# 64x64 products of a WKV-7 recurrence: from two array quadrants to four, with the inverse's factors regrouped

## The edit

For heads j = 2 and 3 some results are written to the other partition half. Each product names `at` (whether its inputs of those heads lie on the swapped half) and `to` (whether its output does). The loop order becomes j, j+2 side by side, so that four successive products use the four combinations of input half and output half; heads 0, 1 and heads 2, 3 write to different PSUM banks. Swapped results are used by later products on the half where they lie, and come back in another product. The six PSUM banks become three pairs of two with six result slots of 256 columns in each bank of the pair.

```diff
-        def product(bank, lhs, rhs, step):
-
-            for j, t, h in each():
-                mm = pe.matmul(self.bank[bank][h, j, t], lhs[h, j, t], rhs[h, j, t], start=True, stop=True)
+        def each():
+
+            for a in range(PAIRED):
+                for c in range(chunks):
+                    for j in (a, a + PAIRED):
+                        for half in range(2):
+                            yield j, slice(c * C, (c + 1) * C), half
+
+        def way(j, half, at, to):
+
+            far = j >= PAIRED
+            return HEADS[half ^ (far and at)], HEADS[half ^ (far and to)]
...
+        def product(slot, lhs, rhs, step, at, to):
+
+            for j, t, half in each():
+                h, o = way(j, half, at, to)
+                mm = pe.matmul(self.place(slot, j, t)[o], lhs[h, j, t], rhs[h, j, t], start=True, stop=True)
             done(mm, step)
```

`turned` (transposes by a product with an identity), `grams` (64 weights columns, 128 moving) and `chunk` (the serial part) are changed in the same way. `place` picks the bank pair:

```diff
+    def place(self, slot, j, t):
+
+        pair, s = slot
+        return self.two[pair][:, (j // PAIRED) * 512 + s * 256 + (j % PAIRED) * T:][:, t]
```

The factors are regrouped: sums such as X2 + X1 were adds on VectorE after a product, now a factor gets the identity added first (`with_one`) and the next product takes the sum in. The chain has the same number of products; `Lk*Vp` is made once per turn (step LV), not as a term of RH in each chunk, and `KR*S` of the output is a step of its own (rS) that ScalarE copies and VectorE adds at the end:

```diff
-        v.wait(pe, "L2", turn)
-        g.wait(pe, "X1", turn)
-        product(3, R[4], R[5], "X2")
-        a.wait(pe, "N2", turn)
-        product(2, R[3], R[4], "L4")
-        a.wait(pe, "L4", turn)
-        v.wait(pe, "X2", turn)
-        product(5, R[1], R[0], "X3")
...
+        a.wait(pe, "N2", turn)
+        v.wait(pe, "L2", turn)
+        product(A0, R[3], R[4], "L4", 1, 0)
+        v.wait(pe, "IL2", turn)
+        g.wait(pe, "X1", turn)
+        product(C0, R[1], R[5], "X2", 1, 0)
+        a.wait(pe, "Kt", turn)
+        a.wait(pe, "X2", turn)
+        v.wait(pe, "IL4", turn)
+        product(B0, R[4], R[0], "X3", 0, 1)
...
-            chunk(1, c, [(self.KR[:, 0], self.S), (self.Lk, self.Vp)], ("RH", c))
-            a.wait(pe, ("RH", c), turn)
-            chunk(2, c, [(R[3], self.RH)], ("R2", c))
+            chunk(B0, c, [(self.KR[:, 0], self.S)], ("RH", c), 0, 1)
+            v.wait(pe, ("RH", c), turn)
+            chunk(B1, c, [(R[3], self.RH)], ("R2", c), 1, 0)
             a.wait(pe, ("R2", c), turn)
             v.wait(pe, "Q3", turn)
-            chunk(3, c, [(R[0], self.R2)], ("SA", c))
+            chunk(A1, c, [(R[0], self.R2)], ("SA", c), 0, 1)
+            chunk(B0, c, [(self.KR[:, 1], self.S)], ("rS", c), 0, 0)
             a.wait(pe, ("SA", c), turn)
-            chunk(4, c, [(self.KR[:, 1], self.S), (self.Mb, self.SA), (self.Mk, self.Vp)], ("O", c))
-            chunk(5, c, [(self.KB[:, 0], self.Vp), (self.KB[:, 1], self.SA)], ("S", c))
+            chunk(C0, c, [(self.Mb, self.SA), (self.Mk, self.Vp)], ("O", c), 1, 0)
+            chunk(C1, c, [(self.KB[:, 0], self.Vp), (self.KB[:, 1], self.SA)], ("S", c), 1, 0)
```

The portions of projection products between the steps are divided anew, with the same total:

```diff
-FILL_AT = {"g": 30, "kn": 40, "bon": 45, "KtT": 8, "BtT": 8, "L4": 7, "X3": 8, "yt": 7, "Y2": 7, "Y4T": 7,
-           ("RH", 0): 3, ("R2", 0): 3, ("SA", 0): 4, ("S", 0): 3, ("RH", 1): 4, ("R2", 1): 4, ("SA", 1): 4, ("S", 1): 48}
+FILL_AT = {"g": 26, "kn": 36, "bon": 40, "gk": 9, "KtT": 8, "L4": 3, "X2": 8, "BtT": 5, "LV": 3, "Y2": 8, "Y4T": 5, "Q2": 8,
+           ("RH", 0): 5, ("R2", 0): 5, ("rS", 0): 3, ("S", 0): 10, ("RH", 1): 5, ("R2", 1): 5, ("rS", 1): 3, ("S", 1): 50, "OT": 4}
```

More of the change, by code:

```diff
@@ L663 @@
 DVE_STEPS = ["one", "ssm", "z0", "z1", "sig"] + per_chunk("scan") + ["t1", "t2", "k2", "kkn", "b", "rho", "kap", "bh", "kh", "bv",
-             "Nd", "Mb", "Ld", "Lk", "Mk", "Lo", "L2", "X2", "X3", "y", "Y2", "Q2", "Q3"] + per_chunk("Sa", "S") + [
-             "sum", "mean", "oc", "var", "varm", "on", "yg", "yb", "yv", "yr"]
-ACT_STEPS = ["tz", "W", "Wi", "g", "Vp", "Kt", "N2", "Bt", "L4", "yt", "Y2T", "Y4T"] + per_chunk("RH", "R2", "SA") + ["osq"]
+             "Nd", "Mb", "Ld", "Lo", "Lk", "Mk", "L2", "IL2", "IL4", "X3", "y", "Y2", "IY2T", "IY4T", "Q3"] + per_chunk("RH", "Sa", "S") + [
+             "o", "sum", "mean", "oc", "var", "varm", "on", "yg", "yb", "yv", "yr"]
+ACT_STEPS = ["tz", "W", "Wi", "g", "N2", "Vp", "Kt", "X2", "yt", "Bt", "Y2T", "LV", "Q2"] + per_chunk("R2", "SA", "Oa") + ["osq"]
 POOL_STEPS = ["rr", "kn", "rk", "X1", "Q1", "rstd"]
-PE_STEPS = ["ss", "V", "wa", "g", "kn", "bon", "gb", "gl", "gk", "KtT", "N2", "L2", "BtT", "X2", "L4", "X3", "y", "yt",
-            "Y2T", "Y2", "Q2", "Y4T", "Q3"] + per_chunk("RH", "R2", "SA", "O", "S") + ["OT"]
-FILL_AT = {"g": 30, "kn": 40, "bon": 45, "KtT": 8, "BtT": 8, "L4": 7, "X3": 8, "yt": 7, "Y2": 7, "Y4T": 7,
-           ("RH", 0): 3, ("R2", 0): 3, ("SA", 0): 4, ("S", 0): 3, ("RH", 1): 4, ("R2", 1): 4, ("SA", 1): 4, ("S", 1): 48}
+PE_STEPS = ["ss", "wa", "g", "kn", "bon", "gb", "gl", "gk", "N2", "L2", "V", "KtT", "L4", "X2", "X3", "BtT", "y", "yt",
+            "LV", "Y2T", "Y2", "Y4T", "Q2", "Q3"] + per_chunk("RH", "R2", "SA", "rS", "O", "S") + ["OT"]
+FILL_AT = {"g": 26, "kn": 36, "bon": 40, "gk": 9, "KtT": 8, "L4": 3, "X2": 8, "BtT": 5, "LV": 3, "Y2": 8, "Y4T": 5, "Q2": 8,
+           ("RH", 0): 5, ("R2", 0): 5, ("rS", 0): 3, ("S", 0): 10, ("RH", 1): 5, ("R2", 1): 5, ("rS", 1): 3, ("S", 1): 50, "OT": 4}
 BLOCK = 3 * KD
@@ L676 @@
 HEADS = (slice(0, 64), slice(64, 128))
+PAIRED = NP // 2
+A0, A1, B0, B1, C0, C1 = ((pair, s) for pair in range(3) for s in range(2))
 SAMPLE_FILL = 180
 EARLY = ["E0", "E1", "E2", "E3"]
-ACT_PLACES = EARLY + ["KtT", "N2", "BtT", "L4", "yt", "Y2T", "Y4T"] + per_chunk("RH", "R2", "SA") + ["END"]
+ACT_PLACES = EARLY + ["N2", "KtT", "X2", "yt", "Y2T", "Q2"] + per_chunk("R2", "SA", "rS") + ["END"]
 LO_EARLY, LO_MIDDLE, LO_LATE = "early", "middle", "late"
@@ L699, in __init__ @@
                         self.his.setdefault((c, place), []).append(nxt)
-                        late = ACT_PLACES.index(place) > ACT_PLACES.index("L4")
+                        late = ACT_PLACES.index(place) > ACT_PLACES.index("X2")
                         lo = (c + 1, LO_EARLY) if place == "END" else (c, LO_LATE if late else LO_MIDDLE)
@@ L722, in blocks, with halves, rows_of, bcm2 @@
         return self.passes(c, place) // BLOCK
+def halves(ap):
+    return ap.rearrange("p (w a) t -> p w a t", w=2)
+def rows_of(ap):
+    return ap.rearrange("p (w a) (c t) -> p w (a c) t", w=2, t=C)
+def bcm2(ap, w, m):
+    return ap.unsqueeze(1).unsqueeze(1).broadcast_to([ap.shape[0], w, m, ap.shape[1]])
 def tile_turn(n):
@@ L751, in __init__ @@
         self.sq, self.L, self.rk, self.t, self.b = R[1], R[2], R[3], R[4], R[5]
-        self.RH, self.R2, self.SA, self.osq = R[1], R[2], R[4], R[3]
+        self.RH, self.R2, self.SA, self.osq, self.Oa = R[1], R[2], R[4], R[3], R[5]
         self.Wi = self.Vp = self.z[:, 0:NP, :]
@@ L757, in __init__ @@
         self.bv = self.W[:, :, 0:C]
-        self.two = [ctx.enter_context(nc.psum_tensor(f"wkv_two{j}", [P, 1024], F32)) for j in range(2)]
-        one = [ctx.enter_context(nc.psum_tensor(f"wkv_ps{j}", [P, 512], F32)) for j in range(2)]
-        banks = [self.two[j // 2][:, (j % 2) * 512:(j % 2 + 1) * 512] for j in range(4)] + [t[:, :] for t in one]
+        self.two = [ctx.enter_context(nc.psum_tensor(f"wkv_two{j}", [P, 1024], F32)) for j in range(3)]
+        banks = [self.two[j // 2][:, (j % 2) * 512:(j % 2 + 1) * 512] for j in range(6)]
         self.raw_bank = banks
@@ L764, in __init__ @@
         self.both = [t[:, 0:NP * T * 2].rearrange("p (a w t) -> p a w t", w=2, t=C) for t in self.two]
+        self.slot = [[t[:, :].rearrange("p (w s n) -> p w s n", w=2, s=2)[:, :, s, :] for s in range(2)] for t in self.two]
         self.rows_loaded = ctx.enter_context(nc.semaphore("rows_loaded"))
@@ L773, in __init__, with out, out_chunk @@
         self.pe_s = Steps(ctx, nc, "wkv_pe", PE_STEPS)
+    def place(self, slot, j, t):
+        pair, s = slot
+        return self.two[pair][:, (j // PAIRED) * 512 + s * 256 + (j % PAIRED) * T:][:, t]
+    def out(self, slot):
+        return self.slot[slot[0]][slot[1]].rearrange("p w (a t) -> p w a t", t=C)
+    def out_chunk(self, slot, c):
+        return self.slot[slot[0]][slot[1]].rearrange("p w (a t) -> p w a t", t=T)[:, :, :, c * C:(c + 1) * C]
     def cv(self, name, n):
@@ L780, in sync_rows @@
         self.dve_s.wait(sp, "bv", turn - 1)
+        self.pe_s.wait(sp, "V", turn - 1)
         sp.dma_start(self.xs[:, :, 0:n], self.k.proj[0:R_PROJ, cols].rearrange("(r p) t -> p r t", p=P)).then_inc(self.rows_loaded, 16)
@@ L792, in pool_front @@
         f.wait(pool, "kk", turn)
-        self.pe_s.wait(pool, "Y4T", turn - 1)
-        self.act_s.wait(pool, ("RH", CH - 1), turn - 1)
         self.pe_s.wait(pool, ("R2", CH - 1), turn - 1)
@@ L834, in vector_turn @@
         p.wait(dve, "ss", turn)
-        op(dve.tensor_scalar(k.knorm[0:T, :], self.raw_bank[3][0:T, 0:NH], 1e-24, None, ALU.max), "ssm")
+        op(dve.tensor_scalar(k.knorm[0:T, :], self.raw_bank[5][0:T, 0:NH], 1e-24, None, ALU.max), "ssm")
         p.wait(dve, "wa", turn)
@@ L873, in vector_turn, with masked, with_one, copy @@
         tt(self.bv, split(self.bank[4]), split(self.xs[:, 8:12, :]), ALU.mult, "bv")
+        def masked(out, slot, mask, name):
```

(196 more changed lines are left out.)

## What the kernel has to compute

```python
sa = jnp.einsum("bhvk,bhk->bhv", S, kk_t)
S = (S * w_t[:, :, None, :]
     - sa[..., None] * (kk_t * a_t)[:, :, None, :]
     + v_t[..., None] * k_t[:, :, None, :])
o_t = jnp.einsum("bhvk,bhk->bhv", S, r_t)
```

## Baseline

| | before |
|---|---|
| time, median of 3 | 4198.7 us |
| profiled execution: its own time, span | 4194.6 us, 4192.9 us |
| TensorE matmul busy | 3870.2 us, 92% of the span |
| VectorE, ScalarE, GpSimd busy | 1764.8, 1155.0, 415.9 us |
| recurrence, from its first to its last turn's first step | 541.4 to 1830.1 us |
| mean granted TensorE clock | 0.96 |

### Profiler output for the unedited kernel

The page is one execution under the profiler, slowest core; times in us unless marked ns, Lnnn a source line. Parts: engine busy times, 40 slices in busy tenths (PEclk is TensorE's granted clock), DMA queues, the critical chain, the costliest instruction groups (busy, mean ns, idle before and its releaser), DMA issues. The chain is left out here.

```text
span 4192.9 us, 77282 instructions
## 1 busy us (share of the span) xinstructions
PE 3870.2 (92%) x32984; PEld 3301.1 (79%) x32984; DVE 1764.8 (42%) x3060; ACT 1155.0 (28%) x1942; POOL 415.9 (10%) x317
## 2 busy tenths in 40 slices
PE   6699989999999999974996999599999999999998
PEld 2399978888888888862665999477778888888886
DVE  2633333333333333323885333343544455454443
ACT  2311112222222212211664121222333333243332
POOL 1310111111111211110000000000010110001001
PEclk9899999999999999986997999799999999999999
DMA  6622211111111111115004333323234333433332
GB/s 205 209 68 69 71 57 56 44 46 59 49 46 58 49 46 59 35 29 188 19 19 143 122 108 98 87 81 106 81 91 137 96 96 106 121 95 96 115 97 70
DMA packets 491794, 359.16 MB, mean 86 GB/s; under 512 B 25025, under 2 KB 477273, under 8 KB 490465
## 3 DMA queue, kind: packets, MB, share of 16 engines
q1 hardware_dynamic: 443456, 295.24, 23.7%
q10 hardware_dynamic: 48032, 59.46, 4.0%
HBM read 273.30 MB, written 81.34 MB: 85 GB/s over the span
## 5 line engine op out<-in xcount | busy, mean ns | idle before, releaser
L544 PE MATMUL proj_ps<-h_hi,w_hi 128*128 128x416 f32 x1680 | 603.5, 359 | 17.5 <-POOL w_lo L529 17.4
L544 PE MATMUL proj_ps<-h_hi,w_lo 128*128 128x416 f32 x1680 | 600.8, 358 | 0.0
L544 PE MATMUL proj_ps<-h_lo,w_hi 128*128 128x416 f32 x1680 | 598.8, 356 | 0.0
L1678 PE MATMUL ff_ps<-h_hi,ff_hi 128*128 128x512 f32 x1024 | 407.2, 398 | 21.0 <-DVE ff_lo L2182 21.0
L1678 PE MATMUL ff_ps<-hidden_hi,ff_hi 128*128 128x512 f32 x1024 | 403.7, 394 | 1.8 <-DVE ff_lo L2182 1.8
L1678 PE MATMUL ff_ps<-h_hi,ff_lo 128*128 128x512 f32 x1024 | 400.6, 391 | 0.0
L1678 PE MATMUL ff_ps<-h_lo,ff_hi 128*128 128x512 f32 x1024 | 400.6, 391 | 0.0
L1678 PE MATMUL ff_ps<-hidden_lo,ff_hi 128*128 128x512 f32 x1024 | 399.3, 390 | 0.0
L1678 PE MATMUL ff_ps<-hidden_hi,ff_lo 128*128 128x512 f32 x1024 | 398.8, 389 | 0.0
L2069 ACT ACTIVATE ff_hi<-ff_raw 128x1024 fp32r<-128x1024 f32 x256 | 270.5, 1057 | 395.3 <-PE ff_ps L1678 389.2
L2182 DVE TENSOR_TENSOR ff_lo<-ff_raw,ff_hi 128x1024 fp32r<-128x1024 f32 x256 | 316.5, 1237 | 122.7 <-ACT ff_hi L2069 122.5
(11 more groups left out here) (313 smaller groups left out, 6004.4 us busy)
## 6 DMA issues: line engine op xcount, KB each, us to landing
ff_raw<-in_w_ff SPq DMA_DIRECT2D x256, 512.0 KB, 4.0
keep_proj<-proj_out ACTq DMA_DIRECT2D x140, 208.0 KB, 1.9
ada_w<-in_w_ada SPq DMA_DIRECT2D x24, 1024.0 KB, 5.9
w_raw<-in_w_in SPq DMA_DIRECT2D x42, 512.0 KB, 3.8
gates<-keep_proj SPq DMA_DIRECT2D x80, 208.0 KB, 2.5
keep_proj<-proj_out SPq DMA_DIRECT2D x70, 208.0 KB, 1.9
rows_mixed<-keep_proj SPq DMA_DIRECT2D x16, 896.0 KB, 5.4
x_then_x<-keep_xT SPq DMA_DIRECT2D x40, 208.0 KB, 2.5
```

The costliest lines, as they stand in the source:

```text
L544: mm = pe.matmul(self.ps[u][:, 0:BW], w[:, par, kk, :], a[:, kk, cols], start=(kk == 0 and j == 0), stop=(kk == KD - 1 and j == 2))
L1678: mm = pe.matmul(out, w(i), x(kt), start=(first and i == 0 and j == 0), stop=(last and i == n - 1 and j == 2))
```

## A guess before measuring

TensorE was taken as the limit in the recurrence; 12.9 us a turn over about 16.5 turns gives 213 us at best, less 30 to 35 us for waits: 4198.7 - 180 = about 4019 us, predicted 4020, range 3970 to 4125.

## Measured

Change in run time: -4.5%.

The changed kernel takes 4008.7 us (median of 4 runs, 4002.28 to 4009.66), against 4198.0 us before in the same sessions: 0.9547 of it, 95% interval 0.953 to 0.9563. That is 189 us off. The prediction was 4020 us, 3970 to 4125.

A forecast was written before the change was run, and what follows sets the result against it.

The forecast's parts named there:

- the limit: In the recurrence TensorE sets the pace, busy 196.05 of 200 us, so what the small products give up comes off the end.
- the rate of four: In the recurrence's small products, two at a time become four, as input halves and column halves overlap; 0.5 us a step.
- the number of steps that gain: In each turn, all 26 steps' worth gain 0.43 us each and two grams 0.85 us each: 12.9 us a turn.
- the waits: In each turn, smaller portions and shorter steps uncover waits for evacuations: 2 us a turn, 30 to 35 us back.
- The rival: In the small products, weight loads or issue hold the rate at two, regrouping adds 2 us a turn: 4230 us; slower 0.07.
- the sum: Over about 16.5 turns of the recurrence, 213 us at best less 30 to 35 us of waits: 180 us off.

## Looking back

### Why the prediction was right, and where two of its terms were wrong

**The main cause.** The 64x64 products of the recurrence run on four quadrants of the array at once where they ran on two. TensorE sets the pace there (196 of 200 us busy before, 198 after), so nearly each microsecond that they give up comes off the end. A step of 16 such products (32 matmul records) goes from 0.93 to 0.47 us between starts, and a gram, the step with 128 moving columns, from 1.75 to 0.92 us. In both kernels records of 64 moving columns start in groups that are 0.058 us apart; a group has two records before and, in a step that uses four quadrants, four after. With every product put back on its own half and all the rest of the change kept, the kernel took 4170.4 us, against 4008.7 us for the change and 4198.0 us before. 162 of the 189 us are the four quadrants.

**What was right: the limit, and the rate of four.** The forecast put together three readings of the trace before. The first is that two quadrants that differ in both halves run together. There two records start 0.007 us apart, and the next two 0.058 us after them in a step of 64 moving columns, 0.109 us after them in a gram. The second is that products that differ only in the input half overlap, in the w/a product (L1111) with their results in two banks. The g product behind it (L1116) has the same 128 columns and 128 moving columns, but inputs of 128 partitions. Both at a clock of 1.00:

```profile
1337.33 1.16 PE L1111 MATMUL wkv_two<-rows_mixed,w_a_up 64*128 64x128 f32 x16
1338.42 1.16 PE L1116 MATMUL wkv_two<-rows_mixed,g_up 128*128 128x128 f32 x8
```

So 16 records take the time of 8: from start to start one record of g takes 0.112 us, two of w/a take 0.112 us, and two of a gram 0.109 us. A record with 64 partitions of inputs is no shorter than one with 128, 0.272 us to its modelled end in w/a and 0.275 us in g, so two of w/a overlap where one of g runs. At a clock of 0.50 two records of w/a took 0.207 us; the forecast had 0.50 us for two products (four records) from the whole step's 2.08 us, against 0.22 us for two products of a gram at a clock of 1.00.

The third is that weight loads that differ only in the column half overlap (eight of 64 columns in 0.31 us). The records of a turn's first step (L1101, weights of 128 columns, 2 moving columns) start 0.112 us apart, so a load of 64 columns takes 0.056 us if the load sets that pace, an estimate, and eight of them one after the other 0.45 us. The readings hold together as well: eight records in 0.117 us. In a four-quadrant step each row half takes four weight loads and four matmuls in that time. By the same estimate the four loads alone would need 0.22 us one after the other, which the measured 0.117 us rules out. So loads to the two column halves of one row half overlap each other. Two loads of one quadrant would by that estimate take 0.112 of the 0.117 us. Its two matmuls would take 0.109 us, an estimate from the 0.109 us of a gram's record with twice the moving columns. One after the other the four need 0.22 us, so the loads overlap running matmuls of their own row half as well.

**What was wrong: the number of steps that gain.** The forecast let all 26 steps' worth of products of a turn (128 tokens) go to half, 12.9 us a turn. But a step uses four quadrants only if heads 2 and 3 change sides in it. Where a step reads and writes them on the same half, the four neighbours use two quadrants twice. These are the steps named N2, L2, LV, Y2T, Y2, OT and the two rS, seven steps' worth; N2 and L2 together kept their 1.9 us. 19 x 0.46 + 2 x 0.86 = 10.5 us a turn was to be had, and with the crossed products taken away a turn grew from 67.3 to 77.4 us, 10.1 us. The code had it: `at` and `to` are equal in these calls. With these steps written crosswise too (the inverse and the state are then not computed) N2 and L2 took 1.01 us and the kernel 3960.2 us, 49 us less: the term that was counted and wasn't there.

**What was wrong the other way: the waits.** The forecast took 2 us a turn, 30 to 35 us, back for waits that shorter steps uncover. They hardly came. Between the first steps of turns 1 and 17 TensorE was idle for 30.1 us (1266.0 less 1235.8 busy) with every product on its own half and for 33.7 us (1105.1 less 1071.3) in the changed kernel, so the shorter steps uncover 3.6 us in all, 0.2 us a turn. And the rest of the change took waits away, for which the forecast had no term: the kernel before was idle there for 47.0 us (1287.2 less 1240.2). One cause is the portion of projection products behind OT, the step that transposes a turn's output at its end. Before, TensorE waited there 0.89 us in each turn for VectorE to take OT's result, and in six of the turns 2 to 16 the granted clock then stood at 0.50: the w/a product took 2.08 in place of 1.16 us. Such a portion alone, put into the kernel before, took 20 us off (4179.3 us), though a new wait of 0.4 us a turn came up ahead of OT. That leaves some 9 us for the regrouped factors and the other portions, of the 28 us by which the version with every product on its own half was faster than the kernel before, if the parts add up. The traces show waits of about that size that are gone in that version: 4.3 us in all for VectorE's update of the state at the chunks' starts, and 3.0 us in turn 4 for GpSimd's low part of the projection weights, behind which the clock stood at 0.50 for 3.4 us. Which edit removed them was not tried.

**So the sum was right by two errors that cancel**, which is luck: 213 - 33 = 180 us by the forecast, 162 + 28 = 190 us by the runs.

**The rival** (weight loads or issue hold the rate at two, the regrouped chain adds waits, and the time goes to 4230 us) fell on both counts: the rate is four, and with the rate at two the regrouped kernel took 4170.4 us, less than before. VectorE's added work, 1810.6 us busy against 1764.8 us, didn't lengthen the time.

**What stays open.** The change also puts the two results of one column half into two banks. Whether four quadrants could run with both in one bank was not tried.

### What to carry to other kernels

Where TensorE is the limit and products are small, count the quadrants that neighbouring products use, by where each reads and where it writes; here independent pairs on the other two quadrants, with results in other banks, brought a step to half its time, from 0.93 to 0.47 us. Count it for each step, not for the kernel: a layout that swaps halves pays only in the steps that swap (N2 and L2 kept their 1.9 us without the swap and took 1.01 us with it), and the chain has to be arranged so that as many as possible do. And look at what TensorE does at the seams of a loop: a wait of 0.9 us a turn had the slower clock behind it in six turns, and moving four parts of 240 of the filler work there ended the slower clock at the seams, more than halved the wait and took 20 us off 4200 us.

### What the runs showed of the hardware that was not expected

- In these traces TensorE starts matmuls out of program order where their quadrants differ. With straight and crossed products (result on the same half as the inputs, or on the other) in separate halves of a step, ten records of a step started before the last two of the gram ahead of it in the program, the first 0.3 us before, and the border inside a lone step hid 0.18 us. In the changed kernel too, the first two records of the crossed step V (start at 1244.90 us) start before the last two of the straight step L2 (1244.95 us). Of the order of their ends the records say nothing, as ends are modelled. The gain of an order is therefore less sharp than that of a placement: the order alone was worth 62 us, the crossed placement 162 us.
- The stall at a turn's start was the same, 0.88 or 0.89 us, in every turn from 2 to 16, but the clock fell behind it in only six of the fifteen, for 3.4 us each. With that stall gone and one of 0.4 us ahead of OT in its place, the clock fell at none of these starts. In both of these kernels it fell in turn 4 too, for 3.4 us, behind a wait of 3.0 us for projection weights.
- Eight records, with their eight weight loads, started in 0.117 us, one in 0.0146 us on average. Within a group of four they start 0.007 us apart. The issue of instructions was not the limit down to these distances.
